# Moving the four output-gate products of each expert stage from expert pair 6 to expert pair 0

### What is the reference?

```python
sh1p, sc1p, g1p, sh2p, sc2p, g2p = modulation(c_ctx, w_ada[i], b_ada[i])
...
xp = xp + g1p * yp
xs = xs + g1s * ys
hp = rmsnorm(xp, norm_g[i, 1]) * (1.0 + sc2p) + sh2p
...
xp = xp + g2p * hier_moe(hp, moe_w_group[i], moe_b_group[i], moe_w_expert[i], moe_b_expert[i],
                         moe_w_gate[i], moe_w_up[i], moe_w_down[i])
...
h = jax.nn.silu(jnp.einsum('nd,edf->nef', xt, w_gate)) * jnp.einsum('nd,edf->nef', xt, w_up)
h = h * combine.astype(h.dtype)[:, :, None]
y = jnp.einsum('nef,efd->nd', h, w_down)
```

### Which lines change?

```diff
--- before.py
+++ after.py
@@ -57,7 +57,6 @@
 LOW = 6300
 SIDE = (0, 1, 1)
 LAST_BANKS = [(6, 4), (2, 3), (5, 7)]
-GATE_PAIR = 6
 
 CONST = {}
 
@@ -734,7 +733,6 @@
 
                     pe.wait_ge(s["wc_ready"], at_pass[0] + 1)
                     pe.wait_ge(s["oe_ready"], it * 2 + 1)
-                    need(pe, n, "gate_ready", 8)
                     last_pair(0, 0, True, True).then_inc(s["last_mm"], 1)
                     last_pair(1, 0, True, False)
                     last_pair(2, 0, True, True)
@@ -751,13 +749,13 @@
 
                     pe.wait_ge(s["xe_act"], it + 1)
 
-                    gating = i == GATE_PAIR and isinstance(it, int)
+                    opening = first and isinstance(it, int)
                     gate_up(i, 0, 0, it)
-                    if gating:
+                    if opening:
                         pe.wait_ge(s["passes_ready"], 1)
                         gate(n, m["diag"], 1, 0, 6)
                     gate_up(i, 0, 1, it)
-                    if gating:
+                    if opening:
                         gate(n, m["diag"], 1, 1, 6)
                     if last:
                         pe.wait_ge(s["placed"], at_pass[0] * PLACED + LAST_WEIGHTED)
@@ -1723,15 +1721,15 @@
                     rows(p * PAIRS)
 
                 def body(i, it, first, last):
-                    gating = i == GATE_PAIR and isinstance(it, int)
                     if not last:
                         onehots(i + 1)
-                    if gating:
-                        gate_diagonal(n, m["diag"], 5, 1, 0)
-                        gate_diagonal(n, m["diag"], 5, 1, 1)
                     if first:
                         if isinstance(it, int):
+                            gate_diagonal(n, m["diag"], 5, 1, 0)
+                            gate_diagonal(n, m["diag"], 5, 1, 1)
                             places()
+                            gate_diagonal(n, m["diag"], 5, 1, 2)
+                            gate_diagonal(n, m["diag"], 5, 1, 3)
                             if n == 0:
                                 columns(1, 0, 0, 4, 2)
                         rows_of_pass(at_pass[0])
@@ -1749,9 +1747,6 @@
                         dve.wait_ge(s["silu"], it * 2 + (e + 1))
                         v.tensor_tensor(m["hh"][:, e, :], m["sg"][:, e, :], bank[2 + e][:, 256:512], ALU.mult)\
                             .then_inc(s["h_ready"], 1)
-                        if gating and e == 0:
-                            gate_diagonal(n, m["diag"], 5, 1, 2)
-                            gate_diagonal(n, m["diag"], 5, 1, 3)
                     if not last:
                         rows(it + 1)
```

### What does the profiler show before the change?

One profiled execution on the slowest core, in us unless ns is written; L12 is line 12 of the kernel. 1 busy time (PEld: TensorE's weight loads), 2 busy tenths in 40 slices (PEclk: granted clock), 3 DMA queues, 4 the chain that ended last, 5 costly groups with the idle time before them and its releaser, 6 DMA issues.

```text
span 1204.5 us, 20026 instructions
## 1 busy us (share of the span) xinstructions
PE 1126.8 (94%) x8604; PEld 674.0 (56%) x8604; DVE 416.9 (35%) x1086; ACT 228.6 (19%) x530; POOL 118.4 (10%) x213
## 2 busy tenths in 40 slices
PE   4999999997999899999998999989989999999985
PEld 1666666664444676666663444435545766665642
DVE  2165556555613330000103654217733510001105
ACT  3211110110221411111111311127712311111110
POOL 0343344333000000000001000000000000000001
PEclk9999999999999999999999999999989999999998
DMA  9985354436931369999998942237741399999994
GB/s 347 305 268 162 94 148 134 141 141 232 409 115 50 140 251 375 425 424 426 427 425 318 388 156 70 97 147 266 255 179 70 104 374 426 425 424 427 425 389 150
DMA packets 100737, 317.08 MB, mean 263 GB/s; under 512 B 3856, under 2 KB 38976, under 8 KB 85280
## 3 DMA queue, kind: packets, MB, share of 16 engines
q1 hardware_dynamic: 93296, 298.05, 64.7%
q10 hardware_dynamic: 5248, 10.97, 2.3%
q0 software_dynamic: 2096, 6.67, 1.7%
HBM read 304.67 MB, written 11.01 MB: 262 GB/s over the span
## 4 chain that ended last, share of the span: by engine, by line
PE 77%; DMA 14%; DVE 4%; ACT 2%; issue 2%; SPq 0%; POOL 0%; ACTq 0%; DVEq 0%
PE bank L695 13%; PE bank L844 11%; PE bank L1041 10%; PE bank L719 7%; PE bank L605 7%; PE bank L684 5%; PE bank L500 4%; PE bank L853 4%; PE bank L971 3%; DMA ring<-in_moe_w_up 3%; DMA moe_ring<-in_moe_w_up 3%; DMA ring<-in_moe_w_down 3%; DMA moe_ring<-in_moe_w_down 3%; DMA ring<-in_w_ada 2%; PE bank L869 2%
## 5 line engine op out<-in xcount | busy, mean ns | idle before, releaser
L695 PE MATMUL bank<-ring,xn 128*64 128x256 f32 x1536 | 170.3, 380 | 3.9 <-DMA ring<-in_moe_w_up 3.0
L695 PEld LDWEIGHTS bank<-ring,xn 128*64 128x64 f32 x1536 | 110.7, 137 | 66.3 <-issue 7.9
L844 PE MATMUL bank<-uT,ring 128*128 128x384 f32 x384 | 135.1, 496 | 0.0
L1041 PE MATMUL bank<-ring,uT 128*128 128x512 f32 x288 | 126.9, 594 | 2.9 <-ACT uT L1150 1.6
L1750 DVE TENSOR_TENSOR moe_hh<-xn,bank 128x256 f32<-128x256 f32 x32 | 13.5, 421 | 298.2 <-ACT xn L1234 298.2
L844 PEld LDWEIGHTS bank<-uT,ring 128*128 128x128 f32 x384 | 69.2, 190 | 42.4 <-issue 2.2
L684 PE MATMUL bank<-moe_g,moe_h 128*128 128x128 f32 x768 | 92.2, 277 | 0.4 <-DVE moe_g L1644 0.4
L684 PEld LDWEIGHTS bank<-moe_g,moe_h 128*128 128x128 f32 x768 | 88.2, 192 | 6.1 <-issue 6.1
L1041 PEld LDWEIGHTS bank<-ring,uT 128*128 128x128 f32 x288 | 53.4, 190 | 66.3 <-issue 65.2
L719 PE MATMUL bank<-ring,xn 128*64 128x512 f32 x384 | 86.0, 599 | 1.9 <-DMA ring<-in_moe_w_down 1.9
L2138 POOL TENSOR_TENSOR moe_flag<-con 128x1 f32<-128x1 f32 x2 | 0.4, 193 | 856.8 <-DMA ring<-in_moe_w_down 856.8
(11 more groups left out here) (274 smaller groups left out, 1267.8 us busy)
## 6 DMA issues: line engine op xcount, KB each, us to landing
ring<-in_w_ada SPq DMA_DIRECT2D x24, 2048.0 KB, 10.7
ring<-in_moe_w_gate SPq DMA_DIRECT2D x24, 2048.0 KB, 18.1
ring<-in_moe_w_up SPq DMA_DIRECT2D x24, 2048.0 KB, 22.3
ring<-in_moe_w_down SPq DMA_DIRECT2D x20, 2048.0 KB, 25.5
ring<-in_hgrn_w_in SPq DMA_DIRECT2D x32, 512.0 KB, 7.7
moe_ring<-in_moe_w_gate SPq DMA_DIRECT2D x8, 2048.0 KB, 22.5
moe_ring<-in_moe_w_up SPq DMA_DIRECT2D x8, 2048.0 KB, 24.2
moe_ring<-in_moe_w_down SPq DMA_DIRECT2D x8, 2048.0 KB, 20.8
```

The lines of the kernel that those rows point to most:

```text
L695: last = mm(bank[2 + e][64 * g:64 * g + 64, 256 * part:256 * part + 256], m["xe"][:, k, 64 * e:64 * e + 64], cols(slot)[:, k, 256 * g:256 ...
L844: last = mm(to[:, 0:TOK], w[:, k, f, :], uT[:, k, :], start=(k == 0), stop=(k == KC - 1))
L1041: last = mm(bank[b % 2][:, :], uT[:, k, t * P:(t + 1) * P], cols(slot)[:, k, :], start=(k == 0), stop=(k == KC - 1))
```

### How fast was the old version?

| what | value |
|---|---|
| median of 3 runs | 1206.32 us (1204.13 to 1209.13) |
| the profiled execution's own time | 1206.32 us |
| its span in the profile | 1204.5 us |
| TensorE busy | 1126.8 us (94%) |
| VectorE busy | 416.9 us (35%) |
| ScalarE busy | 228.6 us (19%) |
| HBM read | 304.67 MB, mean of all traffic 263 GB/s |
| chain that ended last | PE 77%, DMA 14%, DVE 4% |

### What happened to the run time?

The kernel now needs 0.79% more time.

| | before | with the change |
|---|---|---|
| median | 1205.55 us (1202.04 to 1209.13, 9 runs) | 1215.03 us (1212.48 to 1219.48, 9 runs) |
| ratio | | 1.0079, 95% interval 1.0064 to 1.0094 |
| span of the profiled execution | 1204.5 us | 1215.4 us |
| TensorE busy | 1126.8 us | 1132.4 us |

The account below looks back on a forecast made before the run. TensorE was taken to set the pace in pair 0, the weight stream in pair 6; 4.45 us in each of two layers, 8.9 us, on 1206.3 us gave 1215.2 us, range 1210.5 to 1218.5.

Parts of the forecast that it names:

- The size of the four gates: Pair 6 against pair 0, first gate_up to hh transposes, 21.20 against 16.75 us: four gates cost 4.45 us of TensorE anywhere.
- VectorE adds nothing: Pair 0: two diagonals take 1.29 us, and the third gate, near 441 us, comes after the last diagonals; no added time.
- Pair 6 gives nothing back: Pair 6: weights set the pace, so taking the gates out saves nothing; TensorE only waits longer.
- The delay goes through to the end in full: Pair 0's gates delay slot releases; the stream's restart moves by 4.45 us, carried to its end in each of two layers.
- wherever TensorE is busy: Rival in the pair 1 test: gates cost wherever TensorE runs without weight waits; 8.9 us, near 1215 us; no chance given.
- The rival that the forecast named: Stream absorbs pair 0's delay, pair 6 saves 4.45 us: time near 1206 us; chance 0.13 given for within 0.5%.

### Why was the prediction right?

The change moves four gate products of each expert stage, with their diagonals and copies, from pair 6 to pair 0. It makes the kernel slower by 9.5 us (1205.55 to 1215.03 us), because 4.5 us more of TensorE in pair 0 delay the release of weight slots just when the stream of weights has run dry, in each of two layers. 1215.2 us were forecast, as 8.9 us on top of a median of 1206.3 us. That the sum comes within 0.2 us is in part luck: the median of more runs before lies 0.8 us lower, and the rise is 0.6 us larger.

- **The size of the four gates.** It was read from pair 6 as 4.45 us, by comparing the same stretch with and without gates. In pair 0 they took 4.48 us. Reading the difference of two stretches took in the fills and drains between products. The bare rows after the change, 1.13 us three times and 1.02 us, sum to 4.41 us, part of it overlapped with the products behind them.

- **VectorE adds nothing.** The forecast put the last diagonals ahead of the third gate. They ended at 440.00 us, the gate began at 442.81 us with no wait.

- **Pair 6 gives nothing back.** The forecast was that TensorE would only wait longer there. From pair 6's first gate_up to pair 7's last it took 46.08 us without the gates and 46.11 us with them, and with the gates left out altogether the kernel took 1207.45 us, not the 1197 us that a saving of 4.45 us in each layer would have made. One detail was not foreseen: TensorE did not only wait. In a wait of 3.17 us its clock fell to half, and the next gate_up took 6.54 us instead of 3.67 us. That too was hidden, as it used up time that TensorE would else have waited in: with the gates left out altogether no such fall came in layer 0, and the same stretch took 46.14 us.

- **The delay goes through to the end in full.** The stream idled only until pair 0's down product released two slots. Counted from the first gate_up, that release came 4.47 us later, and the last gate_up of the stage 4.58 us later in layer 0 and 4.49 us in layer 1. Behind the hole the stream ran without a gap, so it could not catch up. With four dummy products in pair 0 and all else as before, the kernel took 1216.00 us: neither the diagonals, nor the copies, nor the emptied pair 6 are needed to make the loss.

- **Why pair 0, and not "wherever TensorE is busy".** With the same gates in pair 1, where TensorE runs as densely and waits on no weights either, the kernel took 1206.88 us, and the stages grew by 0.60 and 0.46 us instead of 4.5 us, though pair 1 itself lasted 4.48 us longer. There the stream restarted as early as before, 27.11 us after the first gate_up, and the six loads issued from then on lasted nearly until the late release at 488.40 us: the traffic only dipped, to 322 GB/s at the least in a slice of 1.5 us. What sets the price of work on TensorE in this stage is whether the stream is about to run dry, not how busy TensorE is.

The rival that the forecast named, that the stream takes up the delay and TensorE, as near to the limit in pair 6, wins it back there, is ruled out: with the gates left out of pair 6 the kernel was no faster.

The two profiled executions differ by 10.9 us, more than the medians. The stages make 9.07 us of it. The first gate_up of layer 0 came at 428.49 to 429.95 us in the five executions profiled, and the stretch between the stages, with the same work in all of them, took 317.03 to 320.92 us, so the 1.39 us ahead of the first stage and the 2.08 us between the two are not put down to the change. Behind the second stage the kernel before took 1.64 us longer, with two rows at a lower clock that the other execution did not have.

The Trainium skill, "Perfetto Trace Analysis", section "Optimization Strategy", says that a kernel can have several regimes in which the most contended engine changes over time. The trace agrees: within one expert stage of the kernel before, TensorE sets when the stream restarts, at 455.60 us, and behind that the DMA engines, at 406 to 436 GB/s in the slices of 6 us from 459 to about 630 us, set when the last weights land.

The Trainium skill, "DMA: Bandwidth & Descriptors", section "Measured", gives 425 GB/s for a transfer of 16 MB issued from GpSimd. The stream here, of 2 MB loads issued from SyncE, ran at the same rate: 426 and 425 GB/s in the two windows of 27 us from 477 to 531 us before the change.

### What carries over to other kernels?

When a stream of transfers runs saturated to the end of a stage, look for its last idle slice: work ahead of it that delays what restarts the stream cost its full length here, and work behind it was nearly free as long as issued loads remained to be moved. An average of 94% busy on TensorE hides this, and so does the absence of waits on TensorE; the slices of the DMA engines and the release times in the queue show it. Filler work belongs behind the hole; one pair further on it cost about half a microsecond a stage here.

### What did the runs show of the hardware that was not expected?

The granted clock fell to half, 1.2 of 2.4 GHz, in a wait of 3.17 us in pair 6 of the changed kernel. These windows (stretch, us, busy time of PE, PEld, DVE, ACT and POOL, granted clock, DMA share, GB/s) show the wait, and the half clock behind it:

```profile
606.00:609.00 3.00, 3.00 (x30) 1.76 (x26) 0.00 (x0) 0.00 (x0) 0.00 (x0) 1.00 0.98 418
609.00:612.00 3.00, 0.09 (x2) 0.00 (x0) 0.00 (x0) 0.00 (x0) 0.00 (x0) 0.88 0.97 401
612.00:615.00 3.00, 2.74 (x14) 1.60 (x16) 0.00 (x0) 0.00 (x0) 0.00 (x0) 0.50 1.02 426
615.00:618.00 3.00, 3.00 (x18) 1.67 (x16) 0.00 (x0) 0.00 (x0) 0.00 (x0) 0.50 1.02 426
618.00:621.00 3.00, 3.00 (x28) 2.51 (x25) 0.42 (x1) 0.38 (x1) 0.00 (x0) 0.98 1.06 448
```

In layer 1 a wait of 3.16 us was followed by a gate_up of 5.36 us, and with the gates in pair 1 a wait of 2.34 us by one of 5.31 us; with the gates left out, waits of 1.39 and 1.62 us in layer 0 brought no such fall.

The same idle time does not always bring it. Behind the last gate_up of both layers the kernel runs the same short products after the same waits: in the kernel before 1.69 us for that gate_up, then 1.01 and 0.69 us. In layer 0 it ran them at the full clock:

```profile
643.07 1.98 PE L614 MATMUL bank<-con 128*128 128x512 f32 x4 [0.69 <-ACT xn L1240]
644.98 3.65 PE L719 MATMUL bank<-ring,xn 128*64 128x512 f32 x16
```

In layer 1 of the same execution it had the lower clock, 0.53 of full in the window from 1171 to 1174 us, and the first row of four products took 3.10 us and the down product 4.18 us:

```profile
1170.42 3.10 PE L614 MATMUL bank<-con 128*128 128x512 f32 x4 [0.69 <-ACT xn L1240]
1173.45 4.18 PE L719 MATMUL bank<-ring,xn 128*64 128x512 f32 x16
```

The changed kernel ran them in layer 1 at the full clock, in 1.98 and 3.65 us:

```profile
1182.96 1.98 PE L613 MATMUL bank<-con 128*128 128x512 f32 x4 [0.69 <-ACT xn L1238]
1184.88 3.65 PE L718 MATMUL bank<-ring,xn 128*64 128x512 f32 x16
```

That is 1.65 us, all of what the two executions differ by behind the second stage, and a reason not to read a microsecond from a single profile's span.
